# Hybrid encoder layer: the norm of the differential heads, issued per group instead of per pair of groups

**Trace summary.** The page is one execution under the profiler, slowest core; times in us unless marked ns, Lnnn a source line. Parts: engine busy times, 40 slices in busy tenths (PEclk is TensorE's granted clock), DMA queues, the critical chain, the costliest instruction groups (busy, mean ns, idle before and its releaser), DMA issues.

```text
span 1110.6 us, 19111 instructions; the slowest of 8 cores (1104.8 to 1110.6 us)
## 1 busy us (share of the span) xinstructions
PE 1030.1 (93%) x6704; PEld 519.9 (47%) x6704; DVE 559.3 (50%) x896; ACT 483.2 (44%) x613; POOL 270.5 (24%) x264
## 2 busy tenths in 40 slices
PE   4899999999988677899998999999999999999995
PEld 1344455655865344444444444444444444444442
DVE  3364345444566765567574464333333333335788
ACT  2233465665667688355376758200320031013344
POOL 3254203012131200046358766700000000000002
PEclk9999999999989677899999999999999999999998
DMA  9903402020856720300004202222140314020122
GB/s 147 212 20 66 87 1 39 1 40 1 134 96 134 178 71 2 114 1 1 1 1 76 39 14 64 36 41 47 30 76 1 50 28 76 1 38 1 76 114 114
DMA packets 16108, 63.07 MB, mean 57 GB/s; under 512 B 2320, under 2 KB 3600, under 8 KB 11920
## 3 DMA queue, kind: packets, MB, share of 16 engines
q0 software_dynamic: 7056, 38.28, 20.5%
q1 hardware_dynamic: 8960, 23.56, 6.1%
HBM read 89.62 MB, written 8.39 MB: 88 GB/s over the span
## 4 chain that ended last, share of the span: by engine, by line
PE 80%; DVE 7%; issue 5%; ACT 4%; DMA 2%; POOL 1%; DVEq 0%; ACTq 0%; POOLq 0%
PE psall L739 62%; PE psall L848 5%; PE psall L957 3%; PE psall L819 3%; PE psall L827 2%; PE psall L860 2%; PE psall L764 2%; DMA arena<-xt 2%; DVE psall L1280 1%; PE psall L925 1%; ACT arena L1040 1%; DVE arena L1190 1%; ACT arena L1070 1%; ACT arena L1045 1%; PE psall L745 1%
## 5 line engine op out<-in xcount | busy, mean ns | idle before, releaser
L739 PE MATMUL psall<-arena 128*128 128x512 bf16 (+1 forms) x3488 | 756.9, 375 | 8.6 <-DVE arena L1264 3.8
L739 PEld LDWEIGHTS psall<-arena 128*128 128x128 bf16 x3488 | 338.7, 98 | 393.7 <-issue 20.0
L1103 ACT ACTIVATE arena<-psall 128x1024 f32<-128x1024 f32 x64 | 65.2, 1024 | 306.3 <-PE psall L739 305.8
L1040 ACT ACTIVATE arena<-psall 128x1024 bf16<-128x1024 f32 (+1 forms) x144 | 132.7, 978 | 53.1 <-PE psall L819 52.8
L1359 DVE TENSOR_TENSOR arena<-arena,psall 128x1024 bf16<-128x1024 f32 x64 | 77.9, 1221 | 133.5 <-ACT arena L1103 133.5
L651 POOL TENSOR_TENSOR arena<-arena 128x1024 f32<-128x1024 f32 x32 | 75.4, 2356 | 92.8 <-ACT arena L1075 92.8
L645 POOL DMA_DIRECT2D arena<-wp x29 | 16.2, 559 | 308.9 <-PE psall L739 299.0
L1045 ACT ACTIVATE arena<-psall 128x1024 bf16<-128x1024 f32 (+1 forms) x72 | 70.3, 1001 | 22.6 <-DVE psall L1280 22.2
L848 PE MATMUL psall<-arena 128*128 128x129 bf16 x1088 | 77.9, 223 | 1.8 <-DVE arena L1190 1.5
L653 POOL TENSOR_TENSOR arena<-arena 128x1024 f32<-128x1024 f32 x32 | 75.3, 2353 | 4.6
L848 PEld LDWEIGHTS psall<-arena 128*128 128x128 bf16 x1088 | 65.2, 99 | 19.4 <-issue 15.0
(11 more groups left out here) (116 smaller groups left out, 810.8 us busy)
## 6 DMA issues: line engine op xcount, KB each, us to landing
arena<-wp POOLq DMA_DIRECT2D x30, 1024.0 KB, 9.7
arena<-x SPq DMA_DIRECT2D x4, 2048.0 KB, 10.0
out<-arena SPq DMA_DIRECT2D x15, 512.0 KB, 2.7
arena<-lnp SPq DMA_DIRECT2D x3, 1024.0 KB, 8.4
arena<-wp POOLq DMA_DIRECT2D x8, 256.0 KB, 17.7
arena<-xt POOLq DMA_DIRECT2D x8, 256.0 KB, 21.7
arena<-xt POOLq DMA_DIRECT2D x2, 1024.0 KB, 45.6
arena<-arena SPq DMA_DIRECT2D x32, 64.0 KB, 10.0
```

Of the source, the lines that this page charges most:

```text
L739: i = e.matmul(out, lhs, rhs, start=n == 0, stop=n == len(pairs) - 1)
L1040: empties(e.activation(p[:, :, 0:w], pspair(b)[:, :, 0:w], AF.Exp, scale=0.125), it)
L1103: e.activation(rl[n % 2].rearrange("p (t n) -> p t n", t=2), pspair(b), AF.Relu).then_inc(s_relu, 1)
```

**Old kernel.**

- time, median of 3 runs: 1112.61 us (1111.57 to 1112.76)
- the profiled execution: 1112.17 us, span 1110.6 us (core 5)
- spans of the 8 cores: 1104.8 to 1110.6 us, clock 0.960 to 0.976
- TensorE matmul busy: 1030.1 us (93%)
- VectorE, ScalarE, GpSimd busy: 559.3 (50%), 483.2 (44%), 270.5 us (24%)
- chain that ended last: TensorE 80%, VectorE 7%, issue 5%, ScalarE 4%
- mask memset, L689 (GpSimd): x32, mean 213 ns

**Reference program.**

```python
def diff_attention(q, k, v, lam_vecs, lambda_init, subln_g):      # 4 heads, q/k pairs of dim 64, v dim 128
    ...
    p = jax.nn.softmax(jnp.where(allowed, s, NEG_INF), axis=-1)   # allowed: key chunk <= query chunk (64)
    a = p[:, 0] - lam * p[:, 1]
    o = jnp.einsum('bhqk,bkhe->bqhe', a.astype(v.dtype), v)
    ...
    return rms_norm(o, subln_g) * (1.0 - lambda_init)             # over the 128 values of a head

# per core: x is (2048, 1024)
y = concat(diff_attention(...), chunk_rel_attention(...)) @ w_o   # 8 chunk heads, 8 previous chunks + own, bias
x = layer_norm(alpha * x + y)
x = layer_norm(alpha * x + cross_attention(x, mem))               # 4 heads, 256 memory tokens
x = layer_norm(alpha * x + square(relu(x @ w_up)) @ w_down)       # 1024 -> 4096 -> 1024
```

**Change tried.** The squares of each group are issued from the unit after the one that closes it (a short group's at least three units after the long one's), VectorE's sums become a unit of their own (`sd`) two units later, root and scaling stand three units after the squares, and the transposes six units after them (ten for the last group).

```diff
+    normed = [0]
...
         if closes(m):
             kind, g, h, _ = ATT[m]
-            if kind == "d" and h == 3 and DIFF_SEQ.index(g) % 2 == 1:
-                long = DIFF_SEQ[DIFF_SEQ.index(g) - 1]
-                apart = (1, 2, 2, 3, 4, 6, 7) if g != DIFF_SEQ[-1] else (1, 3, 4, 6, 9, 11, 12)
-                for n, unit in zip(apart, (("sq", long), ("sq", g), ("rs", long, g), ("nm", long), ("nm", g), ("dt", long),
-                                           ("dt", g))):
-                    later.setdefault(m + n, []).append(unit)
+            if kind == "d" and h == 3:
+                first = m + 1
+                if DIFF_SEQ.index(g) % 2 == 1:
+                    first = max(first, normed[0] + 3)
+                normed[0] = first
+                end = 10 if g == DIFF_SEQ[-1] else 6
+                for n, unit in ((0, ("sq", g)), (2, ("sd", g)), (3, ("rs", g)), (3, ("nm", g)), (end, ("dt", g))):
+                    later.setdefault(first + n, []).append(unit)
...
@@ VectorE's program
-                elif k == "sq":
+                elif k == "sd":
                     g = it[1]
                     n = DIFF_SEQ.index(g)
                     if n >= 2:
```

**Forecast.** TensorE was taken to set the pace, idling only where another engine comes late. Savings of 8.7 us, less 1.2 us for the mask and 1 us for the second root, gave 6.5 us: 1106.2 us, range 1102.5 to 1110.5.

**Effect.** Slower: a run takes 0.59% more time than it did.

The changed kernel is slower: 1119.12 us median against 1112.68 us of the kernel before beside it, a ratio of 1.0059 (95% interval 1.0041 to 1.0076). One of the four executions behind that median was in a slow state, in which one die runs at a lower granted clock (1215.87 us), and the ratio leaves it out.

A forecast was written before the change was run, and what follows sets the result against it.

The forecast's parts named there:

- TensorE sets the pace and idles only where another engine comes late: Differential-head attention with projection fillers: TensorE sets the pace; the norm, once per pair of groups, makes it wait.
- About 3 of the 4.1 us behind the exponentials, and 3.2 us behind a filler's eviction, are saved: Between 140 and 385 us: about 3 of 4.1 us of differential-exponential waits and one 3.2 us filler-eviction wait go.
- The mask behind the squares costs 1.2 us in the first pair: First stage, GpSimd: group 7's squares come before the next unit's mask, so its matmuls start late; 1.2 us lost.
- The second root waits some 1.5 us on ScalarE, which is mostly absorbed; 1 us off: Long group's 2 us scaling precedes short group's squares; second root may wait some 1.5 us, partly absorbed; 1 us off.
- The chunk stage gets about 2.5 us back, since one group's sums, root and eviction leave it: Chunk stage: group 4's norm moves ahead of it, relieving VectorE; about 2.5 us saved of 1.7 and 4.4 us.
- Slower only if every mask falls behind squares or scaling: Strongest way to slower: every stage's mask memset behind GpSimd's squares or scaling, 1.2 us or more twice per stage; chance 0.05.
- Its other half: Second part of the slower case: the waits are not removed but only move to other units.
- that rival: The slower case, masks delayed on GpSimd and waits only moved: about 1115 us; slower had chance 0.05.

The follow-up runs named there:

- the second trace: The unaltered changed kernel run again on another chip, against the kernel before: 1116.83 us against 1111.17 us, ratio 1.0052 (1.0036 to 1.0067).

**Why the prediction was wrong.**

The forecast was 6.5 us less; the kernel took some 6 us more. The main cause: the change took waits out of the queues, but it moved work in front of two things that TensorE needs next, a mask and the combination of a head, which empties the PSUM that the next head accumulates in. 3 to 3.6 us come from the first three pairs of groups: 2.0 us from the first, where the mask waits behind squares on GpSimd and the short group's squares behind the long group's scaling, and 1.0 us from the third. About 2.9 us come from the last pair, where one group's sums and scaling fall on the combination of the last head. With the last pair alone moved the kernel took 0.26% more time, with the first three pairs alone 0.38%, with all 0.52 to 0.59%. With the last pair back in its old place, the mask ahead of the squares in the first pair, and the short group's squares ahead of the long group's scaling in the first and third, but squares, sums and root of the first three pairs still spaced out, it took the time of the kernel before (ratio 1.0000, 0.9987 to 1.0013). In that kernel a gain of 0.9 us in the first pair stands against 0.8 us that the third still lost.

The groups go in pairs, a long one and a short one: 7 and 0, 6 and 1, 5 and 2, 4 and 3. Offsets below are medians over the cores, from when ScalarE starts the exponential of a unit; units 0 to 143 are the steps of the differential heads, 144 to 215 those of the chunk heads, and the last relu stands near the end of the MLP.

- **"TensorE sets the pace and idles only where another engine comes late": right.** The steps of the delay are TensorE waits, and they reach the end: the offset at unit 215 (5.6 us) is still 5.6 us at the last relu in the second trace.
- **"About 3 of the 4.1 us behind the exponentials, and 3.2 us behind a filler's eviction, are saved": right as waits, wrong as time.** The waits fell from 4.1 to 1.1 us, and units 108 to 112 took 5.58 us instead of 8.80. But the next eight units took 16.66 us instead of 12.45. The eviction had stood in front of a chain that the forecast didn't follow: squares, sums, root and scaling of the short group have to end before the next long group's first head can be combined, since both use one buffer. In the third pair only five units lie between; with the short group's squares put ahead of the long group's scaling TensorE waited 2.3 us for that combination and 1.6 us for a filler's eviction instead of 1.8 and 2.5 us for scaled data and the transposes' eviction, and the stretch from unit 108 to 120 was no shorter (22.07 us, 22.24 in the change, 21.25 before).
- **"The mask behind the squares costs 1.2 us in the first pair": right.** TensorE waited 2.2 us there instead of 0.8. With group 7's squares one unit later, unit 40 came at 16.89 us after unit 30 instead of 18.34: 1.45 us.
- **"The second root waits some 1.5 us on ScalarE, which is mostly absorbed; 1 us off": this step failed.** ScalarE did wait (2.3 us in the first pair) and that was absorbed. What followed was not: the scaling behind the root ended at 201.9 us and the combination behind the scaling started at 202.18, 2.5 us late, which cost TensorE 1.5 us. The forecast stopped at the engine it had named and left out the next writer of the buffer. With the short group's squares ahead of the scaling, and the transposes later, unit 48 came 1.4 us earlier.
- **"The chunk stage gets about 2.5 us back, since one group's sums, root and eviction leave it": this step failed, in sign.** They left the stretch where VectorE is behind for the unit ahead of the combination of group 3's last head, and all the chunk bias adds stand behind that combination: unit 146 came 2.9 us later. With the scaling (and the transposes behind it) moved away from it, the delay fell to 1.2 us; that rest is put down to the two sums, which take 1.27 us.
- **"Slower only if every mask falls behind squares or scaling": not how it came.** Of masks only the first pair's cost over 1 us (2.2 us waited; 0.7 in the third pair, none in the second). Its other half did come: the waits moved to other units. The time of that rival, 1115 us, was nearer than the forecast.
- **What a wait does to the clock stood at nothing in the sum.** Behind the 2.2 us wait for the mask TensorE's granted clock fell to 0.50 (its 1.2 GHz level) on two of eight cores, eight matmuls took 3.11 us instead of 1.89, and these cores were 1.4 us further behind; in a second trace of the same kernel it was one core. What it adds to the time of the slowest core was not separated.

Why VectorE's instructions are stretched in the last pair: a `tensor_scalar` of 128x2 elements took 1.04 us instead of 0.23, and ended with GpSimd's first scaling instruction (366.45 + 1.04 against 366.43 and half of 2.03). The two 128x128 ones took 1.34 us instead of 0.48 beside its second. The kernel before had the same in its first norm, where that instruction took 0.95 us and ended with GpSimd's squares, while a copy out of PSUM (0.70 us) and a reciprocal (0.18 us) that ran beside these squares kept their times. So it is not every instruction of VectorE. With the scaling moved behind the combination they took 0.23 and 0.47 us. The Trainium skill, page "SBUF — State Buffer", section "SBUF: two separate sides", says that GpSimd and VectorE, the latter in a two-port mode or with two inputs in SBUF, share one pair of ports under an exclusive lock, taken for a whole instruction by whichever starts first, and that the other blocks. The trace agrees: GpSimd had started 0.02 us earlier, and an instruction that otherwise takes 0.23 us was held 0.8 us. In which mode VectorE ran it is not in the profile.

What stays open is whether a second buffer for the next group's first combination would free the third pair; that was not tried. Between units 146 and 150 the changed kernel gains 0.6 us on the kernel before, and between 150 and 215 it loses 0.6 to 0.7 us; that is less than the cores of the kernel before differ there among themselves (84.5 to 88.3 us), so no cause can be told for it. The price of the stretching at the end of the kernel was not resolved either: with the scaling moved the ratio was 1.0057 (1.0040 to 1.0074).

**What to carry to other kernels.**

When work is spaced out so that no engine waits in its queue, follow each moved item to the next writer of its buffer, not only to the engine that waited: a queue wait that goes away uncovers the data chain it was hiding, and a buffer shared by two groups turns a late scaling into a late start of the next group. Before moving work out of a busy stretch, look at what stands directly behind its new place in the same queue; 1.3 us of sums ahead of a combination went with 1.2 us of delay, about what they take. And keep GpSimd's long instructions off the moment in which VectorE does a short critical chain. Last, where a wait names its releaser, compare the end of each thing that was waited for with the start: twice here the row named a mask or an exponential, and the combination had come last.

**What the runs showed of the hardware.**

A 128x2 `tensor_scalar` on VectorE was held for as long as GpSimd's running 128x512 `tensor_tensor` took (1.04 us instead of 0.23), in three traces, and was back to 0.23 us when GpSimd was idle. Beside GpSimd's squares it took 0.95 us in the kernel before, where a copy out of PSUM (0.70 us) and a reciprocal (0.18 us) beside the same squares were not held.

Behind a wait of TensorE of 2.2 us the granted clock fell to 0.50, the 1.2 GHz level, for about 3.2 us on two cores of eight in one trace of the changed kernel and on one in another; eight matmuls of 128x512 took 3.11 us instead of 1.89.

The granted clock stood at 0.81, between its two levels of 1.2 and 2.4 GHz, for some 12 to 20 us between 584 and 640 us in one execution of the changed kernel, on all cores and with TensorE busy, and not in its second trace; that execution was about 2 us later at the end, which is not shown to come from it (two cores with 15 us at 0.81 were not later). A single trace is not enough to book a late offset to a change.
